# Feed-forward of a diffusion step: both halves of the down projection behind the first gate block, with the first tile's convolution taps between their additions

## The chip, the cores and the metric

The kernel runs on one core of one Trainium2 chip. The metric is the device time of one execution in microseconds, the median of several runs. Engines are named as in the profile: PE (TensorE matmuls), PEld (its weight loads), DVE (VectorE), ACT (ScalarE), POOL (GpSimd), SP (SyncE, which issues the weight transfers).

## The reference, cut to what matters

A trunk of two layers runs over 128 context tokens and 1024 latent tokens (a grid of 16 rows by 64), 1152 tokens in all, with D = 1024 features. Each layer has a mixer and then a gated feed-forward with a depthwise convolution. Only the second part is touched by the change:

```python
def conv_ffn(xn, w_in, conv_w, conv_b, w_out, rows):
    a, v = _split(xn @ w_in, (D_FF, D_FF))          # D_FF = 2816
    if rows is None:
        a = dwconv_seq(a, conv_w[1])                # context: 3 taps
    else:
        a = dwconv_grid(a, conv_w, rows)            # latents: 3x3 = 9 taps
    h = jax.nn.gelu(a + conv_b) * v
    return h @ w_out
```

All is float32. The kernel makes each product from three matmuls: operands are split into a high part (`wh`, `xh`, `hh`) and a low part (`wl`, `xl`, `hl`), and high times high, high times low and low times high are added in PSUM.

## The kernel before, in words

**Tiling.** Features lie on the partitions, tokens on the free axis, in three groups of 384 tokens (`tg(c)`). D_FF is cut into 22 tiles of 128 features, handled in 11 pairs (`FP`). Within a pair, `a0` and `a1` are the gate projections of the two tiles (the branch that is convolved), `v0` and `v1` the value projections of the same tiles. `d0` and `d1` are the two halves (512 output features each) of the down projection of the pair before. Each of these six is a block with its own weights, 128 x 1024 floats, and each is 72 matmuls.

**PE.** `ffn` (L1140) runs pair 0 without down projection, then a loop of 10 turns: a0, d0, a1, d1, v0, v1. In the first layer a piece of conditioning (`ada`, L793, 16 small pieces of work: 8 weight loads with 2-column matmuls) follows each of the four projections; the second layer has none. `project_all` (L780) writes the three PSUM banks `pj[0..2]`, one for each token group, after `pj_free`. `down_half` (L1094) makes 12 groups, one for each of 4 output tiles and 3 token groups, of 6 matmuls each. The groups go round the four PSUM banks `mb[0..3]`: group j waits on `mb_free` of its bank, that is for DVE's addition of group j - 4. d0 waits first for `hl_ready` of both tiles (L1097). `down_last` (L1111) does the last pair's two halves behind the loop.

**DVE.** `pair` (L2163) loads the taps' weights (`set_taps`), then for t = 0, 1 runs `down_half(t)` (L2130) and the taps of tile t. `down_half` adds each group's bank to the sum `y` in SBUF (L2141, PSUM and SBUF in, SBUF out), and after groups 3, 7 and 11 places one tap of tile t (`if j % 4 == 3: conv_tap(half, j // 4)`). The other nine taps of the tile follow the block in one piece. `conv_tap` (L2097): taps 0 to 8 work on the 1024 latents (the first is a multiplication at L2112, the others multiply-and-add at L2114, with `pad` and `cc` both in SBUF), taps 9 to 11 on the 128 context tokens. Each tap waits for its own end before DVE goes on. Tap 0 of a tile waits for `a_padded`, tap 11 sets `conv_done`. Behind both tiles come `value(0)` and `value(1)` (L2116: product with the values, then `hl` from `hh`). A `give` (L1749) adds and goes on without waiting; a `link` (L1744) waits.

**ACT.** `pair` (L1620): `pads` (L1590) copies the gate projection of a tile from PSUM into the padded tile and sets `a_padded`, for tile 0, then tile 1; then `gelu(0)`, `values(0)`, `gelu(1)`, `upper(0)`, `values(1)`, `upper(1)`. `gelu` waits for `conv_done`, `upper` (which makes `hh`) for DVE's product, `values` for the value projection, whose banks it frees.

**Weights.** SP loads each block into one of two raw buffers in the order of consumption, and in the first layer also the 512 KB of each `ada` piece into one single buffer, in a fixed pattern: `stream("ffn_b", FP - 1, "wawwawwawa")` (w: a block, a: an ada piece). A load of an ada piece waits until PE has used the piece before. `ffn_blocks` (L2305) lays the blocks out in DRAM in PE's order. POOL splits each block into `wh` and `wl` (`split`, L701: L706 and L708, two operations on 128 x 1024 in SBUF) as soon as PE has finished the block two places before it, which had the same buffers (`w_used`). The order is written out by hand; there is no planner.

Semaphore values are counted with a `Tally`, so that PE, DVE, ACT, SP and POOL must each go through the same blocks in the same order (`slot()` alternates between the two weight buffers).

Of the kernel before, what the change touches and what calls it, by code (L numbers as in the profile page):

```python
# [374 lines left out]
def build(nc, a):  # L375
# [10 lines left out]
    with ctx:  # L386
        def sem(name):
            return ctx.enter_context(nc.semaphore(name))
# [165 lines left out]
        w_used = [sem(f"w_used{s}") for s in range(2)]  # L554
# [165 lines left out]
        def _(pe):  # L720
            n = Tally()
            blocks = {"n": 0}
# [4 lines left out]
            def exact(out, w_hi_, w_lo_, x_hi_, x_lo_, start, stop):  # L727

                mm(out, w_hi_, x_hi_, start, False)
                mm(out, w_hi_, x_lo_, False, False)  # L730
                return mm(out, w_lo_, x_hi_, False, stop)

            def slot():
                blocks["n"] += 1
                return (blocks["n"] - 1) % 2
# [44 lines left out]
            def project_all(s):  # L780
                for c in range(3):
                    project(s, c)
# [10 lines left out]
            def ada(j):  # L793

                if j == 0:
                    claim(4)
                pe.wait_ge(ada_loaded, n.next(ada_loaded, 16))
                for k in range(KT):
                    last = mm(mb[4][:, 2 * j:2 * j + 2], ada_w[:, k * 128:(k + 1) * 128], cond[:, k, :], k == 0, k == KT - 1)
                last.then_inc(ada_used, 1)  # L800
# [293 lines left out]
            def down_half(half):  # L1094

                if half == 0:
                    pe.wait_ge(hl_ready, n.next(hl_ready, 2))  # L1097
                s = slot()
                pe.wait_ge(w_ready[s], n.next(w_ready[s]))
                for m in range(4):  # L1100
                    for c in range(3):
                        i = (3 * m + c) % 4
                        pe.wait_ge(mb_free[i], n.before(mb_free[i]))
                        n.next(mb_free[i])
                        g = slice(c * TG, (c + 1) * TG)
                        for t in range(2):
                            w = slice(t * 512 + m * 128, t * 512 + m * 128 + 128)
                            ins = exact(mb[i][:, 0:TG], wh[s][:, w], wl[s][:, w], hh[:, t, g], hl[:, t, g], t == 0, t == 1)
                        ins.then_inc(w_used[s] if m == 3 and c == 2 else mb_full[i], 1)
# [30 lines left out]
            def ffn(layer):  # L1140
                with_ada = layer == 0
                for j in range(4):
                    if j:
                        project_all(slot())
                    if with_ada:
                        ada(j)
                with n.loop(pe, f"pe.ffn{layer}", FP - 1):
                    for j in range(4):
                        project_all(slot())
                        if with_ada:  # L1150
                            ada(j)
                        if j < 2:
                            down_half(j)
                return down_last()


# [67 lines left out]
        def _(act):  # L1224
            n = Tally()
            blocks = {"n": 0}
# [12 lines left out]
            def slot():  # L1239
                blocks["n"] += 1  # L1240
                return (blocks["n"] - 1) % 2
# [348 lines left out]
            def pads(t, s):  # L1590

                for c in range(3):
                    job(s, c)
                    if c == 0:
                        fn(padc[t][:, 1:1 + CTX], pj[0][:, 0:CTX], COPY).then_inc(act_order, 1)
                        n.next(act_order)
                    lo = 0 if c == 0 else (c * TG - CTX) // GRID_W
                    hi = ((c + 1) * TG - CTX) // GRID_W
                    off = CTX if c == 0 else 0
                    fn(pad[t][:, 1 + lo:1 + hi, 1:1 + GRID_W],  # L1600
                       pj[c][:, off:TG].rearrange("p (r w) -> p r w", w=GRID_W), COPY).then_inc(pj_free[c], 1)
                    n.next(pj_free[c])
                fn(tick[:, :], eps[:, :], COPY).then_inc(a_padded, 1)
                act.wait_ge(a_padded, n.next(a_padded))
# [7 lines left out]
            def gelu(t):  # L1612
                act.wait_ge(conv_done, n.next(conv_done))
                fn(cc[t][:, :], cc[t][:, :], ACT.Gelu_apprx_tanh, bias=cw[:, t, 9:10]).then_inc(gelu_done, 1)
# [5 lines left out]
            def pair(with_down):  # L1620
                for t in range(2):
                    pads(t, slot())
                    if with_down:
                        n.next(w_used[slot()])
                gelu(0)
                values(0, slot())
                gelu(1)
                upper(0)
                values(1, slot())
                upper(1)  # L1630
# [108 lines left out]
        def _(dve):  # L1739
            n = Tally()  # L1740
            blocks = {"n": 0}
# [16 lines left out]
            def slot():  # L1758
                blocks["n"] += 1
                return (blocks["n"] - 1) % 2  # L1760
# [8 lines left out]
            def full(i):  # L1769
                dve.wait_ge(mb_full[i], n.next(mb_full[i]))  # L1770
# [326 lines left out]
            def conv_tap(t, tap):  # L2097

                grid = tap < 9
                i, j = (tap // 3, tap % 3) if grid else (1, tap - 9)  # L2100
                first = tap in (0, 9)
                if grid:
                    src = pad[t][:, i:i + ROWS, j:j + GRID_W]
                    dst = cc[t][:, CTX:T].rearrange("p (r w) -> p r w", w=GRID_W)
                else:
                    src, dst = padc[t][:, j:j + CTX], cc[t][:, 0:CTX]
                w = cw[:, t, 3 * i + j:3 * i + j + 1]
                done = conv_done if tap == 11 else dve_order
                if tap == 0:
                    dve.wait_ge(a_padded, n.next(a_padded))  # L2110
                if first:
                    link(v.tensor_scalar(dst, src, w, None, ALU.mult), done)  # L2112
                else:
                    link(v.scalar_tensor_tensor(dst, src, w, dst, ALU.mult, ALU.add), done)  # L2114
# [9 lines left out]
            def act_takes(s):  # L2124

                n.next(w_used[s])
                for c in range(2):
                    n.next(pj_full[c])

            def down_half(half):  # L2130

                s = slot()
                for m in range(4):
                    for c in range(3):
                        j = 3 * m + c
                        if j == 11:
                            dve.wait_ge(w_used[s], n.next(w_used[s]))
                        else:
                            full(j % 4)
                        dst = y[:, 4 * half + m, tg(c)]  # L2140
                        give(v.tensor_tensor(dst, dst, mb[j % 4][:, 0:TG], ALU.add), mb_free[j % 4])  # L2141
                        if j % 4 == 3:
                            conv_tap(half, j // 4)

            def down_last():
                slots = (slot(), slot())
# [15 lines left out]

            def pair(turn, with_down, column, saved=0):  # L2163
                set_taps(turn)
                for t in range(2):
                    act_takes(slot())
                    if with_down:
                        down_half(t)
                    for tap in range(3 if with_down else 0, 12):
                        conv_tap(t, tap)  # L2170
                if not with_down:
                    dve.wait_ge(x_saved, saved)
                    link(v.memset(y[:, :, :], 0.0))  # L2173
                for t in range(2):
                    act_takes(slot())
                    value(t)
                if column is not None:
                    conditioning(column)
# [126 lines left out]
def ffn_blocks(w_in, w_out):  # L2305

    def a_(t):
        return by_features(w_in[:, 128 * t:128 * t + 128])

    def v_(t):  # L2310
        return by_features(w_in[:, D_FF + 128 * t:D_FF + 128 * t + 128])

    def down(p):
        pair = w_out[256 * p:256 * p + 256].reshape(2, 128, 2, 512)
        return [pair[:, :, half].transpose(1, 0, 2).reshape(128, 1024) for half in range(2)]
    blocks = []
    for p in range(FP):
        halves = down(p - 1) if p else ()
        for t in range(2):
            blocks.append(a_(2 * p + t))  # L2320
            blocks += halves[t:t + 1]
        blocks += [v_(2 * p), v_(2 * p + 1)]
    return blocks + down(FP - 1)


# [70 lines left out]
```

## Time and profile before

| what | value |
|---|---|
| median of 3 runs | 3751.31 us (3750.95 to 3753.1) |
| the profiled execution's own time | 3756.85 us |
| its span | 3754.8 us |
| mean granted clock of TensorE | 0.937 of full speed |
| PE busy | 3391.4 us (90%) |
| DVE busy | 1936.1 us (52%) |
| ACT busy | 802.2 us (21%) |
| POOL busy | 954.3 us (25%) |
| loop of 10 turns, first layer | about 1108 to 1935 us |
| loop of 10 turns, second layer | about 2883 to 3667 us |

The profiled execution is one of its own, 5.5 us longer than the median of the three timed runs. Between the span and the time of the same execution lie 2.05 us. A turn of the loop in the second layer takes 77.4 or 78.9 us, in the first layer 82.7 us.

A timeline row gives the start in the span, the duration, the engine, the line, the operation, output and input by name, the shape, the count, and in brackets the idle time before it with what ended it. Matmuls overlap: one is shown with 0.34 us and the next starts 0.17 us later.

### The profile page before, as it was taken

How to read it: one execution, taken by the hardware profiler on the slowest of the kernel's cores; microseconds unless marked ns; L12 is line 12 of the kernel's file. 1: busy time of each engine (PE TensorE's matmuls, PEld its weight loads, DVE VectorE, ACT ScalarE, POOL GpSimd, SP SyncE). 2: the span in 40 equal slices, each digit the busy share in tenths (PEclk: the TensorE clock that was granted, in tenths of full speed). 3: DMA queues.
4: the chain of work that ended last, by engine and by line, in shares of the span. 5: the costliest groups of instructions: out<-in, count | busy, mean ns of one | idle time of the engine just before them, and what ended most of it. 6: DMA issues, size and time to landing. Idle time of an engine off the chain costs nothing. (4 is left out here: it accounts for less than half of the span.)

```text
span 3754.8 us, 49335 instructions
## 1 busy us (share of the span) xinstructions
PE 3391.4 (90%) x19579; PEld 3300.5 (88%) x19579; DVE 1936.1 (52%) x2395; ACT 802.2 (21%) x1557; POOL 954.3 (25%) x435
## 2 busy tenths in 40 slices
PE   8799989987899999999997897897888999999996
PEld 8788889987899999999997887786788999999995
DVE  1333332222376666655665242445147777677775
ACT  1333331112131111111113332333122111111110
POOL 1111111111223333233321211111212333334330
PEclk8899999988999999999998898998999999999998
DMA  4111111122321111111222001101230111111112
GB/s 163 41 49 57 57 54 54 66 71 79 113 73 63 56 67 56 67 60 68 73 73 86 31 26 36 43 25 36 86 123 30 40 39 45 39 39 39 39 39 101
DMA packets 86089, 225.58 MB, mean 60 GB/s; under 512 B 8000, under 2 KB 45120, under 8 KB 85872
## 3 DMA queue, kind: packets, MB, share of 16 engines
q1 hardware_dynamic: 44064, 163.16, 12.4%
q10 hardware_dynamic: 41936, 61.17, 4.7%
q8 instruction: 64, 1.05, 0.1%
q14 instruction: 25, 0.20, 0.0%
HBM read 193.89 MB, written 30.41 MB: 60 GB/s over the span
## 5 line engine op out<-in xcount | busy, mean ns | idle before, releaser
L725 PE MATMUL bank<-xh,wh 128*128 128x384 f32 x3888 | 1354.2, 348 | 94.1 <-DVE xl L2093 35.6
L725 PE MATMUL bank<-xl,wh 128*128 128x384 f32 x3888 | 1330.0, 342 | 0.0
L725 PE MATMUL bank<-xh,wl 128*128 128x384 f32 x3888 | 1328.3, 342 | 0.0
L706 POOL TENSOR_TENSOR wh<-raw,ones 128x1024 fp32r<-128x1024 f32 x206 | 408.0, 1981 | 2700.4 <-PE bank L725 1753.4
L725 PEld LDWEIGHTS bank<-xh,wh 128*128 128x128 f32 x3888 | 755.5, 194 | 123.3 <-issue 81.3
L725 PEld LDWEIGHTS bank<-xl,wh 128*128 128x128 f32 x3888 | 755.0, 194 | 0.5
L725 PEld LDWEIGHTS bank<-xh,wl 128*128 128x128 f32 x3888 | 752.9, 194 | 0.0
L2114 DVE SCALAR_TENSOR_TENSOR cc<-pad,cw,cc 128x1024 f32<-128x1024 f32 x352 | 597.4, 1697 | 9.7
L708 POOL TENSOR_TENSOR wl<-raw,wh 128x1024 fp32r<-128x1024 f32 x206 | 541.2, 2627 | 16.2
L725 PE MATMUL bank<-hh,wh 128*128 128x384 f32 x1056 | 370.9, 351 | 45.0 <-DVE y L2141 18.3
L2141 DVE TENSOR_TENSOR y<-y,bank 128x384 f32<-128x384 f32 x480 | 255.9, 553 | 300.9 <-PE bank L725 288.7
L725 PE MATMUL bank<-hl,wh 128*128 128x384 f32 x1056 | 365.8, 346 | 0.0
L725 PE MATMUL bank<-hh,wl 128*128 128x384 f32 x1056 | 365.7, 346 | 0.0
L725 PEld LDWEIGHTS bank<-hh,wh 128*128 128x128 f32 x1056 | 205.7, 195 | 52.5 <-DVE y L2141 24.8
L725 PEld LDWEIGHTS bank<-hl,wh 128*128 128x128 f32 x1056 | 205.7, 195 | 0.0
L725 PEld LDWEIGHTS bank<-hh,wl 128*128 128x128 f32 x1056 | 205.3, 194 | 0.0
L1257 ACT ACTIVATE vv<-bank 128x384 f32<-128x384 f32 x132 | 64.1, 489 | 548.1 <-PE bank L725 547.7
L725 PEld LDWEIGHTS bank<-cond,ada_w 128*128 128x128 f32 x1280 | 159.3, 199 | 13.7 <-DMA ada_w<-in_ada 13.7
L725 PE MATMUL bank<-cond,ada_w 128*128 128x2 f32 x1280 | 154.3, 251 | 13.3 <-DMA ada_w<-in_ada 13.3
L1782 DVE TENSOR_TENSOR diag<-bank,ident 128x384 f32<-128x384 f32 x24 | 13.4, 558 | 253.6 <-PE bank L725 253.3
L2120 DVE TENSOR_TENSOR cc<-cc,vv 128x1152 f32<-128x1152 f32 x44 | 72.2, 1640 | 135.5 <-ACT tick L1610 134.7
L725 PE MATMUL bank<-y 128*128 128x128 f32 x1152 | 141.0, 286 | 0.0
(233 smaller groups left out, 2771.5 us busy)
## 6 DMA issues: line engine op xcount, KB each, us to landing
raw<-in_w SPq DMA_DIRECT2D x206, 512.0 KB, 3.3
ada_w<-in_ada SPq DMA_DIRECT2D x80, 512.0 KB, 3.4
residual_scratch<-y ACTq DMA_DIRECT2D x9, 1536.0 KB, 5.8
xg<-residual_scratch ACTq DMA_DIRECT2D x9, 1536.0 KB, 7.8
xr<-mixer_scratch ACTq DMA_DIRECT2D x16, 576.0 KB, 3.8
front<-in_ada SPq DMA_DIRECT2D x16, 512.0 KB, 8.3
y<-in_x SPq DMA_DIRECT2D x1, 4608.0 KB, 19.6
mixer_scratch<-hout ACTq DMA_DIRECT2D x24, 192.0 KB, 1.9
```

The costliest lines, as they stand in the source:

```text
L706: nc.gpsimd.tensor_tensor(wh[s][:, :], raw[s][:, :], ones[:, 0:1].broadcast_to([128, 1024]), ALU.mult).then_inc(w_hi[s], 1)
L708: nc.gpsimd.tensor_tensor(wl[s][:, :], raw[s][:, :], wh[s][:, :].bitcast(f32), ALU.subtract).then_inc(w_ready[s], 1)
L725: return nc.tensor.matmul(out, lhsT, rhs, start=start, stop=stop)
L1257: fn(out, pj[c][0:out.shape[0], 0:TG], COPY, scale=scale).then_inc(pj_free[c], 1)
L1782: link(v.tensor_tensor(diag[:, :, :], g3(mb[GRAM_BANK[norm]][:, 0:TG]), chunk_row(ident[:, :], 3), ALU.mult))
L2114: link(v.scalar_tensor_tensor(dst, src, w, dst, ALU.mult, ALU.add), done)
L2120: give(v.tensor_tensor(cc[t][:, :], cc[t][:, :], vv[t][:, :], ALU.mult), prod_ready)
L2141: give(v.tensor_tensor(dst, dst, mb[j % 4][:, 0:TG], ALU.add), mb_free[j % 4])
```

## The change

The order of the blocks in a turn becomes a0, d0, d1, a1, v0, v1, on PE, in DVE's and ACT's counting and in the layout in DRAM. On DVE, tap n of tile 0 stands behind group 3n + 2 of d0 (taps 0 to 3), and taps 4 + 2n and 5 + 2n behind group 3n + 2 of d1 (taps 4 to 11). All twelve taps of tile 1 follow in one piece once the second gate block has been copied. SP's pattern, POOL's code, and the pair before the loop and the down projection behind it stay as they are.

```diff
@@ PE, ffn
                         project_all(slot())
                         if with_ada:
                             ada(j)
-                        if j < 2:
-                            down_half(j)
+                        if j == 0:
+                            down_half(0)
+                            down_half(1)
@@ ACT, pair
                 for t in range(2):
                     pads(t, slot())
-                    if with_down:
+                    if with_down and t == 0:
+                        n.next(w_used[slot()])
                         n.next(w_used[slot()])
@@ DVE, down_half
-            def down_half(half):
+            def down_half(half, between):
...
                         dst = y[:, 4 * half + m, tg(c)]
                         give(v.tensor_tensor(dst, dst, mb[j % 4][:, 0:TG], ALU.add), mb_free[j % 4])
-                        if j % 4 == 3:
-                            conv_tap(half, j // 4)
+                        if j % 3 == 2:
+                            between(j // 3)
@@ DVE, pair
                 set_taps(turn)
-                for t in range(2):
-                    act_takes(slot())
-                    if with_down:
-                        down_half(t)
-                    for tap in range(3 if with_down else 0, 12):
+                def taps(t, lo, hi):
+                    for tap in range(lo, hi):
                         conv_tap(t, tap)
+
+                act_takes(slot())
+                if with_down:
+                    down_half(0, lambda n_: taps(0, n_, n_ + 1))
+                    down_half(1, lambda n_: taps(0, 4 + 2 * n_, 6 + 2 * n_))
+                else:
+                    taps(0, 0, 12)
+                act_takes(slot())
+                taps(1, 0, 12)
@@ ffn_blocks
         halves = down(p - 1) if p else ()
-        for t in range(2):
-            blocks.append(a_(2 * p + t))
-            blocks += halves[t:t + 1]
-        blocks += [v_(2 * p), v_(2 * p + 1)]
+        blocks.append(a_(2 * p))
+        blocks += halves
+        blocks += [a_(2 * p + 1), v_(2 * p), v_(2 * p + 1)]
```

## Rows read from the trace of the kernel before

**Rows 1.** Who PE waited for, loop of the first layer (total us, times, longest).
```profile
PE bank L725 <- DVE hl L2122: 5.0, 1, 5.0
```

**Rows 2.** Who PE waited for, loop of the second layer.
```profile
PE bank L725 <- DVE y L2141: 18.3, 10, 1.8
```

**Rows 3.** Chain that ended last, second layer's loop: start us, us, what.
```profile
2926.59 58.85 PE bank L725 x336
2985.93 2.62 DVE cc L2114
2988.58 3.31 DVE cc L2114
...
3000.36 2.50 DVE cc L2114
3003.96 60.38 PE bank L725 x336
```

**Rows 4.** Stretches, second layer: length, busy PE, PEld, DVE, ACT, POOL; PEclk; DMA; GB/s.
```profile
3004.50:3007.50 3.00, 3.00 (x11) 3.00 (x10) 2.02 (x4) 0.08 (x1) 0.00 (x0) 0.50 0.34 131
...
3162.00:3165.00 3.00, 3.00 (x18) 3.00 (x18) 2.79 (x6) 0.39 (x1) 0.00 (x0) 1.00 0.39 153
```

**Rows 5.** Timeline of PE, second layer: first matmuls of blocks, and the one that waited.
```profile
2972.58 0.34 PE L725 MATMUL bank<-hh,wh 128*128 128x384 f32 x1
...
2985.26 0.34 PE L725 MATMUL bank<-xh,wh 128*128 128x384 f32 x1
...
3003.96 0.44 PE L725 MATMUL bank<-hh,wh 128*128 128x384 f32 x1 [1.83 <-DVE y L2141]
...
3039.01 0.33 PE L725 MATMUL bank<-xh,wh 128*128 128x384 f32 x1
...
3051.49 0.34 PE L725 MATMUL bank<-hh,wh 128*128 128x384 f32 x1
```

**Rows 6.** Timeline of POOL, second layer.
```profile
2985.57 1.90 POOL L706 TENSOR_TENSOR wh<-raw,ones 128x1024 fp32r<-128x1024 f32 x1 [8.36 <-PE bank L725]
2987.54 3.25 POOL L708 TENSOR_TENSOR wl<-raw,wh 128x1024 fp32r<-128x1024 f32 x1
...
3053.70 2.41 POOL L708 TENSOR_TENSOR wl<-raw,wh 128x1024 fp32r<-128x1024 f32 x1
```

**Rows 7.** Timeline of DVE, second layer.
```profile
2985.46 0.55 DVE L2141 TENSOR_TENSOR y<-y,bank 128x384 f32<-128x384 f32 x1 [0.50 <-PE bank L725]
...
3003.35 1.95 DVE L2141 TENSOR_TENSOR y<-y,bank 128x384 f32<-128x384 f32 x4
3005.22 0.75 DVE L2112 TENSOR_SCALAR cc<-pad,cw 128x1024 f32<-128x1024 f32 x1
3006.09 0.56 DVE L2141 TENSOR_TENSOR y<-y,bank 128x384 f32<-128x384 f32 x1
...
3010.49 1.28 DVE L2114 SCALAR_TENSOR_TENSOR cc<-pad,cw,cc 128x1024 f32<-128x1024 f32 x1
...
3029.14 2.89 DVE L2114 SCALAR_TENSOR_TENSOR cc<-padc,cw,cc 128x128 f32<-128x128 f32 x2
...
3053.81 0.55 DVE L2141 TENSOR_TENSOR y<-y,bank 128x384 f32<-128x384 f32 x1 [0.50 <-PE bank L725]
```

**Rows 8.** Timeline of ACT, second layer: values of v1, first two token groups.
```profile
3034.53 1.01 ACT L1257 ACTIVATE vv<-bank 128x384 f32<-128x384 f32 x2
```

**Rows 9.** Timeline of PE and DVE, first layer: an ada piece, additions of d1.
```profile
1561.08 1.84 PE L725 MATMUL bank<-cond,ada_w 128*128 128x2 f32 x16
...
1566.65 1.95 DVE L2141 TENSOR_TENSOR y<-y,bank 128x384 f32<-128x384 f32 x4
```

**Rows 10.** Timeline of SP and POOL, first layer: loads behind an ada piece, then the split.
```profile
1590.33 0.33 SPq L620 DMA_DIRECT2D ada_w<-in_ada  x1
1591.21 0.33 SPq L613 DMA_DIRECT2D raw<-in_w  x1
...
1595.98 1.89 POOL L706 TENSOR_TENSOR wh<-raw,ones 128x1024 fp32r<-128x1024 f32 x1 [14.69 <-DMA raw<-in_w]
1597.95 2.38 POOL L708 TENSOR_TENSOR wl<-raw,wh 128x1024 fp32r<-128x1024 f32 x1
```

## The prediction, made before the changed kernel ran

> **What bounds the kernel now.** I read first who PE waited for, once for each layer's loop. In the first layer's ten turns it waited once, 5.0 us, for the low part of h before the first down projection [rows 1]; nothing repeats. In the second layer it waited once in every turn, ten times 1.8 us, for an addition of DVE [rows 2]. The two loops differ in the ada pieces alone, so PE bounds both, and the second has a small stand that the first covers.
>
> The chain that ended last shows where that stand comes from [rows 3]: PE runs 336 matmuls, DVE runs the nine taps left of tile 0 (from 2985.93), and only then, at 3003.35, the first additions of d1 [rows 7]. By then PE has filled the four banks; its group 4 starts at 3003.96 instead of about 3001.9. Six blocks without a stand are four of 12.48 us (3039.01 to 3051.49) and two of 12.68 (2972.58 to 2985.26) [rows 5], 75.28 us; the turn from 2926.59 to 3003.96 took 77.37 [rows 3], so a stand costs 2.1 us. In the first layer the same additions come at 1566.65, when group 4 is due at about 1567.2: the ada piece of 1.7 us behind a1 is the cover [rows 9].
>
> The stand has a second price. The stretch behind it runs at a granted clock of 0.50, TensorE's 1.2 GHz level, in seven of the ten turns, as in the first row, and at 1.00 in three, as in the second [rows 4]. In the chain the same 336 matmuls then take 60.38 us instead of 58.85 [rows 3], 1.53 us.
>
> **What the change removes.** In the new order nothing that fills `mb` follows a long run of taps: behind d1 come a1, v0 and v1, which use `pj`. All ten old stands go: 10 x 2.1 = 21.0 us. The clock loss goes with them: 7 x 1.53 = 10.7 us. Together 31.7 us, all in the second layer. The first has nothing of this kind to give.
>
> **What it adds, step by step.** No instruction is added, but d0 and d1 now come back to back, in both layers, with tile 0's twelve taps between their additions: in d1, two behind every three groups. Three groups are 3 x 1.057 = 3.17 us of PE (12.68 / 12). Additions in a row start 0.465 us apart (four in 1.95, the last taking 0.55), a tap takes 1.28 and frees DVE 0.12 later [rows 7]. In d0 three additions and one tap are about 2.8 us, which fits; in d1 with two large taps about 4.15 us, which doesn't.
>
> Then POOL. At the end of each block it splits the weights of the block two places on: 0.31 us after d0's last matmul L706 starts for 1.90 us, then L708 [rows 6]. DVE's tap that starts at 2985.93 takes 2.62 us and the next 3.31 instead of 1.28 [rows 3]: the first ends 1.08 us after L706, the second 1.10 after L708, which itself took 3.25 instead of 2.41 because the first tap was in its way [rows 6]. They take turns. The additions, with one input in PSUM, keep 0.55 us beside an L708 that keeps 2.41 (3053.81 beside 3053.70) [rows 6, 7].
>
> The same happens in the new order between the halves. Times from d0's last matmul (2985.26 in the rows):
> - tap 3 (behind d0's last addition) starts at 0.67 and ends at 3.29, as the row at 2985.93;
> - d1's additions 0, 1, 2 from 3.42 on; tap 4 is ready at 4.8 but waits for L708, which ends at 5.53 as in the row; tap 4 ends at 6.63, tap 5 at 7.95;
> - addition 3 starts at 8.08. From its start to the matmul released is 0.61 (3003.35 to 3003.96) [rows 5, 7], so group 7 starts at 8.69; it was due at 7 x 1.057 = 7.40. A stand of 1.3 us;
> - additions 4 and 5, then taps 6 and 7, which end at 12.09; addition 6 from 12.21; group 10 starts at 12.82, due without any stand at 10.57. A second stand of about 0.9.
>
> The later taps are small or too late to hold a bank: nothing of d1 is left behind group 11. So the cost of a turn is 2.25 us and some 0.1 for starting again, 2.35 us, in all 20 turns: 47.0 us. The bounds: without POOL in the way, tap 3 ends at 1.95 and tap 5 at 6.4; addition 3 then frees group 7 at 7.2, on time, and only group 10 is about 0.75 late, 0.85 a turn (17 us). With POOL in the way of one more pair of taps, 3.35 us more on DVE [rows 3], it is 5.7 a turn (114 us); nothing puts a second split there, since POOL has one for each block end, 12.7 us apart. I take 2.35, since the collision is copied from rows with the same lead (split 0.31 behind the matmul, tap 0.67 behind it); for details I allow 2.0 to 2.8.
>
> The Trainium skill, page "SBUF — State Buffer", section "Who interferes with whom", gives this turn-taking as a rule that speaks against the change: a DVE instruction with two SBUF inputs and a GpSimd instruction that reads SBUF hold a shared pair of ports in turn, and the second "fully blocks". Taken word for word, a blocked tap would run its whole 1.28 us after POOL's end; the rows give 1.08 and 1.10 [rows 3, 6]. By the rule taps 3 and 4 would each be 0.2 us later, the cost 0.4 us a turn higher, 8 us in all; the sum goes by the rows.
>
> **The clock behind the new stands.** Old stands of 2.0 us brought the 1.2 GHz level seven times in ten; the ada pieces, 1.7 us of thin matmuls [rows 9], brought none in the first loop. The new stands are 1.3 and 0.9 us with 3.2 us of full work between: no loss taken, 0 to 1.53 us a turn kept.
>
> **Edits at nothing.** Tile 1's twelve taps start only when a1 is copied. By the same turn-taking with two splits they end about 7.4 us behind v0, against 5.5 now (3032.03, v0 ending at 3026.5) [rows 5, 7]. ACT's copies of v1 come 1.9 us later than 3034.53 [rows 8]; the first frees its bank about 2.1 us before the next a0 wants it (3039.01) [rows 5]. In the first layer ada pieces add room. `hl` is ready as now, as v1's end sets it. SP's pattern is unchanged while PE uses ada piece 1 later: v1's weights are queued behind piece 2, which waits for piece 1. From such a release to the split's end is 10 us (1590.33 to 1600.33) [rows 10], 11 with a tap in its way; v0 and piece 2 cover 14.2. If these covers failed, the excess would be paid in each turn. ACT's gelu(0) now stands behind the copies of a1 and needs 1.3 us before v0 is ready: hidden.
>
> **The sum.** The profiled execution: 3756.85 - 31.7 + 47.0 = 3772.2 us. The median of the runs lies 5.5 below that execution; the difference of +15.3 is put on the median: 3766.6, say 3767 us. A measurement of this kernel can tell about 0.2% (7.5 us) from no change. The cost at which nothing changes is 31.7 / 20 = 1.59 us a turn.
>
> **Rivals.**
> 1. Forecast, slower: 2.0 to 2.8 us a turn, +8 to +24, 3759 to 3775. Chance 0.70.
> 2. Clock: the new stands also bring the low level, in some or all turns. At seven in ten, 14 x 1.53 = 21 more, 3788; at all, 3798. For: no stand may be needed exactly as long as 2.0. Against: 1.7 us of thin work never did it. Chance 0.10.
> 3. Faster: POOL's split misses the first taps of d1, or the taps bear it better than in the rows, so that DVE keeps up to group 7 and only group 10 stands, 0.85 a turn: 17 - 31.7 = -15, 3736 us. It decides below 1.59 us, that is if tap 5 ends more than about 0.7 us earlier than I count. For: banks have slack of three groups. Against: split and tap have the same lead as at 2985. Chance 0.10.
> 4. Same: a stand of 1.2 to 2.0 us a turn, some of it made up, or SP's and DVE's small gaps shorter: within 7.5 us. Chance 0.10. That the change does not remove the old stands is hardly possible: no `mb` group follows the long run of taps.
>
> The range 3750 to 3788 holds the forecast, most of case 4 and the clock case up to seven in ten. Slower 0.80 (cases 1 and 2), same 0.10, faster 0.10.
>
> **What would show it.** In the profile after: PE waits for additions at L2141 some 40 times, two in a turn, in both layers, about 1.1 and 0.8 us each, where the first layer had none; tap durations of 2.6 and 3.3 us between the halves; turns of 77.6 us in the second layer without the 78.9, and of about 85 in the first instead of 82.7; clock 1.00 in both loops. The forecast is wrong if the first layer's turn stays under 84 us, if low clock stretches follow the new stands, or if a0 waits for ACT's copies of v1.

## The result and the profile after

The changed kernel takes 3767.93 us in the median of six runs, against 3752.2 us of the kernel before in six: a ratio of 1.0042, 95% interval 1.0029 to 1.0055. It is slower by 0.42%, which is small but clear of the noise; the forecast was 3767. A stand, here as in the prediction, is a stretch in which PE waits; a fall is one in which its granted clock is 0.50. The profiled execution took 3770.71 us with a span of 3768.7 us, 13.9 us over the span of before.

Who PE waited for, first in the loop of the first layer, then in that of the second (total us, times, longest us):

```profile
PE bank L725 <- DVE y L2143: 16.7, 20, 1.1
```
```profile
PE bank L725 <- DVE y L2143: 18.3, 20, 1.1
```

The first layer, where nothing repeated before [rows 1], now has two waits in each of its ten turns. The second had ten of 1.8 us [rows 2] and has twenty shorter ones, which come to the same 18.3 us. By this total alone the second layer would seem unchanged; it isn't, as the clock and the turns show.

The chain that ended last, second layer (start us, us, what). It answers to [rows 3]:

```profile
3009.79 2.62 DVE cc L2116
...
3014.01 1.75 DVE cc L2116
3015.79 1.30 DVE cc L2116
...
3021.93 64.99 PE bank L725 x372
...
3099.55 65.02 PE bank L725 x372
```

One turn is 3099.55 - 3021.93 = 77.62 us, and the pieces of 372 matmuls last 64.99 to 65.02 in all nine that the chain shows: no turn is longer than the next. Before, six of the nine pieces of 336 were 1.53 us longer than the other three. The stretches say why (length, busy PE, PEld, DVE, ACT, POOL, granted clock, DMA share, GB/s; first layer's loop, then the second's):

```profile
1085.00:1920.00 835.00, 817.33 (x4885) 810.84 (x4884) 499.64 (x539) 109.91 (x216) 282.86 (x120) 1.00 0.17 62
2930.00:3670.00 740.00, 721.70 (x4113) 715.33 (x4112) 526.40 (x509) 102.13 (x206) 273.43 (x114) 1.00 0.12 40
```

The clock stays at full speed, 2.4 GHz, through both, stands included. PE's timeline over one pass between the halves, from the first matmul of d1 (the rows answer to [rows 5]):

```profile
3009.12 0.34 PE L725 MATMUL bank<-hh,wh 128*128 128x384 f32 x1
...
3017.80 0.44 PE L725 MATMUL bank<-hh,wh 128*128 128x384 f32 x1 [1.13 <-DVE y L2143]
...
3021.93 0.44 PE L725 MATMUL bank<-hh,wh 128*128 128x384 f32 x1 [0.71 <-DVE y L2143]
```

POOL and DVE at the same place [rows 6, 7]:

```profile
3009.43 1.89 POOL L706 TENSOR_TENSOR wh<-raw,ones 128x1024 fp32r<-128x1024 f32 x1 [8.37 <-PE bank L725]
3011.40 3.27 POOL L708 TENSOR_TENSOR wl<-raw,wh 128x1024 fp32r<-128x1024 f32 x1
```
```profile
3009.79 2.61 DVE L2116 SCALAR_TENSOR_TENSOR cc<-pad,cw,cc 128x1024 f32<-128x1024 f32 x1
3012.53 1.48 DVE L2143 TENSOR_TENSOR y<-y,bank 128x384 f32<-128x384 f32 x3
3013.93 3.15 DVE L2116 SCALAR_TENSOR_TENSOR cc<-pad,cw,cc 128x1024 f32<-128x1024 f32 x2
3017.20 1.48 DVE L2143 TENSOR_TENSOR y<-y,bank 128x384 f32<-128x384 f32 x3
3018.60 2.60 DVE L2116 SCALAR_TENSOR_TENSOR cc<-pad,cw,cc 128x1024 f32<-128x1024 f32 x2
3021.32 1.49 DVE L2143 TENSOR_TENSOR y<-y,bank 128x384 f32<-128x384 f32 x3
```

Tap 3 starts 0.67 us behind d0's end and takes 2.61 us beside L706. Tap 4 is held to the end of L708 (3014.67), tap 5 is not held; both are in the row that ends at 3017.08. Addition 3 starts at 3017.20, group 7 at 3017.80. Where the two taps are not held (3018.60) they take 2.60 us, and the second wait is shorter.

**Where the time went.** The first addition of the loop's d0 and the first of `down_last` bound each loop here. These are DVE's rows in the kernel before, then in the changed one (first layer's pair, second layer's pair):

```profile
1123.74 0.55 DVE L2141 TENSOR_TENSOR y<-y,bank 128x384 f32<-128x384 f32 x1 [8.92 <-PE bank L725]
...
1942.54 0.56 DVE L2157 TENSOR_TENSOR y<-y,bank 128x384 f32<-128x384 f32 x1 [1.40 <-PE bank L725]
...
2896.46 0.56 DVE L2141 TENSOR_TENSOR y<-y,bank 128x384 f32<-128x384 f32 x1 [10.53 <-PE bank L725]
...
3676.55 0.56 DVE L2157 TENSOR_TENSOR y<-y,bank 128x384 f32<-128x384 f32 x1 [1.87 <-PE bank L725]
```
```profile
1126.30 0.55 DVE L2143 TENSOR_TENSOR y<-y,bank 128x384 f32<-128x384 f32 x1 [8.91 <-PE bank L725]
...
1964.34 0.56 DVE L2159 TENSOR_TENSOR y<-y,bank 128x384 f32<-128x384 f32 x1 [1.40 <-PE bank L725]
...
2920.07 0.56 DVE L2143 TENSOR_TENSOR y<-y,bank 128x384 f32<-128x384 f32 x1 [10.44 <-PE bank L725]
...
3691.96 0.55 DVE L2159 TENSOR_TENSOR y<-y,bank 128x384 f32<-128x384 f32 x1 [1.88 <-PE bank L725]
```

| between the two rows, us | before | after | difference | order alone (below) |
|---|---|---|---|---|
| first layer | 818.80 | 838.04 | +19.24 | 816.04 |
| second layer | 780.09 | 771.89 | -8.20 | 748.22 |
| all else in the span | 2155.91 | 2158.77 | +2.86 | 2156.04 |

The last column comes from the first experiment, in which PE waits for no addition in either loop. Against it the kernel before loses 2.8 us in the first layer and 31.9 in the second, the changed kernel 22.0 and 23.7.

### The profile page after: what moved, and what is told of

Same layout as the page of the kernel before. It is cut to its first block and busy times, and to the rows that moved or that the text cites. A ratio compares the mean times of both kernels' runs of the same rounds, so it can differ in the third digit from the quotient of the medians.

```text
span 3768.7 us, 49355 instructions
## 1 busy us (share of the span) xinstructions
PE 3389.5 (90%) x19579; PEld 3291.8 (87%) x19579; DVE 1880.7 (50%) x2395; ACT 801.8 (21%) x1557; POOL 953.1 (25%) x435
## 5 line engine op out<-in xcount | busy, mean ns | idle before, releaser
L706 POOL TENSOR_TENSOR wh<-raw,ones 128x1024 fp32r<-128x1024 f32 x206 | 402.9, 1956 | 2716.9 <-PE bank L725 1675.0
L708 POOL TENSOR_TENSOR wl<-raw,wh 128x1024 fp32r<-128x1024 f32 x206 | 545.1, 2646 | 16.2
L2143 DVE TENSOR_TENSOR y<-y,bank 128x384 f32<-128x384 f32 x480 | 247.2, 551 | 233.5 <-PE bank L725 219.7
L1596 ACT ACTIVATE padc<-bank 128x128 f32<-128x128 f32 x44 | 12.1, 276 | 689.3 <-PE bank L725 680.6
L725 PEld LDWEIGHTS bank<-y 128*128 128x128 f32 x1152 | 142.1, 205 | 0.0
```

The lines of the kernel that those rows point to most:

```text
L706: nc.gpsimd.tensor_tensor(wh[s][:, :], raw[s][:, :], ones[:, 0:1].broadcast_to([128, 1024]), ALU.mult).then_inc(w_hi[s], 1)
L708: nc.gpsimd.tensor_tensor(wl[s][:, :], raw[s][:, :], wh[s][:, :].bitcast(f32), ALU.subtract).then_inc(w_ready[s], 1)
L725: return nc.tensor.matmul(out, lhsT, rhs, start=start, stop=stop)
```

## The experiments

Seven kernels ran, in two sets, each set with the kernel before on the same chip. The chip of the first set gave it a median of 3749.17 us, the second 3752.42, so each result is read by its ratio.

**1. The new order alone**, with the old density of taps. Edit to the changed kernel:

```diff
-                        if j % 3 == 2:
-                            between(j // 3)
+                        if j % 4 == 3:
+                            between(j // 4)
...
                     down_half(0, lambda n_: taps(0, n_, n_ + 1))
-                    down_half(1, lambda n_: taps(0, 4 + 2 * n_, 6 + 2 * n_))
+                    down_half(1, lambda n_: taps(0, 3 + n_, 4 + n_))
+                    taps(0, 6, 12)
```

> The new block order with the old density of taps: one tap of tile 0 behind every fourth group of d0 and of d1 (taps 0 to 5), taps 6 to 11 behind d1. Theory (two large taps behind three groups are too dense, POOL's split makes it worse): group 7 of d1 needs nothing late, since addition 4 comes about 6.8 us behind d0 and group 8 is due at 8.5. No stand in either layer, no low clock: 32 us under the kernel before, about 3720. Rival A (the order itself is what costs, by late copies on ACT or late weights): stands remain, at or above the kernel before, 3752 or more. Rival B (the old stands would not have gone): 3752.

Measured: 3721.99 us, ratio 0.9923 (0.9902 to 0.9945). The theory holds, both rivals fall. Neither loop has a wait for an addition. The one wait that the window over the second layer shows is for `hl`, and it lies behind the ten turns: PE starts again at 3641.11, with the first matmul of `down_last`:

```profile
PE bank L725 <- DVE hl L2124: 6.7, 1, 6.7
```

The granted clock is 1.00 in both loops. By the medians the gain is 27 us (29 by the ratio), where I expected 32; the two loops of the profiled executions show 34.6. The profiled execution of the kernel before is a long one, 4.7 us over its median, so what the old stands cost in a usual run may be less than this one shows.

**2. The spacing alone**, in the old order. Edit to the kernel before:

```diff
-                        if j % 4 == 3:
-                            conv_tap(half, j // 4)
+                        if j % 3 == 2:
+                            conv_tap(half, j // 3)
...
-                    for tap in range(3 if with_down else 0, 12):
+                    for tap in range(4 if with_down else 0, 12):
```

> The old block order with only the spacing changed: taps behind groups 2, 5, 8 and 11 of each half, four instead of three, eight left in one piece. Theory: in the second layer the nine taps behind d0 ended 18 us behind it, held up by two splits; one tap fewer lets the context taps finish about 13 us behind d0, before a1's split holds them. Addition 0 of d1 is then on time, the stand and the low clock go: about 3720. Rival (only one tap's 1.3 us is gained): a stand of 0.8 us is left, ten turns, low clock gone: 3752 - 13 - 11 = 3728. Rival (nothing but the order can remove the stand): 3752.

Measured: 3717.72 us, ratio 0.991 (0.9889 to 0.9931). The theory holds; the rival that left 0.8 us a turn is out, since PE waits for no addition. The loops take 816.05 and 748.35 us, within 0.2 us of those of experiment 1, so neither order has a cost of its own. DVE and POOL around the taps left over in the second layer:

```profile
3004.66 11.23 DVE L2114 SCALAR_TENSOR_TENSOR cc<-pad,cw,cc 128x1024 f32<-128x1024 f32 x6
3015.93 0.29 DVE L2112 TENSOR_SCALAR cc<-padc,cw 128x128 f32<-128x128 f32 x1
3016.26 0.74 DVE L2114 SCALAR_TENSOR_TENSOR cc<-padc,cw,cc 128x128 f32<-128x128 f32 x2
```
```profile
3016.72 2.02 POOL L706 TENSOR_TENSOR wh<-raw,ones 128x1024 fp32r<-128x1024 f32 x1 [7.20 <-PE bank L725]
```

These rows are of tile 1, and the spacing is the same for both. The three context taps end at 3017.00, before the split that starts at 3016.72 can hold more than the last. In the chain of before the second of them alone took 2.50 us [rows 3]. One tap of 1.3 us moved up saves its own time and 3.7 us by which two held instructions were longer (1.81 us instead of 0.29, and 2.50 instead of 0.36). So each part of the change, done by itself, removes the old loss, and the two together make a new one.

**3. Three taps behind group 2**, a test of the clock. Edit to the changed kernel:

```diff
-                    down_half(1, lambda n_: taps(0, 4 + 2 * n_, 6 + 2 * n_))
+                    down_half(1, lambda n_: taps(0, (4, 7, 8, 10)[n_], (7, 8, 10, 12)[n_]))
```

> The changed kernel, but in d1 three taps behind group 2 (4 to 6), one behind group 5 (7), two each behind groups 8 and 11. One stand of 2.6 us at group 7 instead of 1.3 and 0.9. Theory on the clock (only a stand as long as the old 2.0 us brings the low level): most turns now show a granted clock of 0.5 behind the stand; at seven in ten 20 x 0.35 + 14 x 1.5 = 28 us over the changed kernel, 3796. Rival (the clock has nothing to do with the length of a single stand): clock 1.00 stays, 7 us over the changed kernel, 3775.

Measured: 3785.64 us, ratio 1.0087 (1.0062 to 1.0112), 0.0045 above the changed kernel's, about 17 us, with an uncertainty of some 10. The two loops of the profile are sharper: 845.41 and 782.77 us, 7.4 and 10.9 more than in the changed kernel, 18.3 together. The direction is the theory's and the amount lies between the two cases. One stand and the stretches behind two of them:

```profile
3030.20 0.63 PE L725 MATMUL bank<-hh,wh 128*128 128x384 f32 x1 [2.46 <-DVE y L2143]
```
```profile
3030.50:3033.50 3.00, 3.00 (x10) 3.00 (x10) 2.79 (x5) 0.00 (x0) 0.00 (x0) 0.50 0.00 0
3110.00:3113.00 3.00, 3.00 (x18) 3.00 (x18) 2.88 (x6) 0.00 (x0) 0.00 (x0) 1.00 0.00 0
```

The first falls to 1.2 GHz, the second doesn't. In the profile five turns of the second layer and two of the first fall, seven of twenty. At 1.5 us each that is 10.5, and the turns without a fall are 20 x 0.36 = 7 us longer (3187.71 - 3109.73 = 77.98 against 77.62): 17.5 us, near the 18.3 of the loops. The 14 turns of my expectation were too many. The edit also raises the two stands' sum in a turn, from 1.84 to 2.46 us, so the experiment doesn't tell whether the length of one stand counts or what two of them come to. The chain shows the turns:

```profile
3030.20 69.69 PE bank L725 x390
...
3109.73 68.16 PE bank L725 x390
...
3187.71 69.50 PE bank L725 x390
```

**4. One tap behind every third group of d1.** Edit to the changed kernel:

```diff
-                    down_half(1, lambda n_: taps(0, 4 + 2 * n_, 6 + 2 * n_))
+                    down_half(1, lambda n_: taps(0, 4 + n_, 5 + n_))
+                    taps(0, 8, 12)
```

> The changed kernel, but in d1 one tap behind every third group (4 to 7), taps 8 to 11 behind d1. Theory: tap 4 ends 6.63 us behind d0, addition 3 frees group 7 at 7.37, due at 7.40: no stand or one of a tenth or two, 3720 to 3724. Rival (the collision with the split alone makes the stands, whatever the number of taps): a stand near 1 us stays, 3740 or more.

Measured: 3717.29 us, ratio 0.9909 (0.9886 to 0.9931), a little under the expected range, and no wait for an addition in the loops. The collision is still there, and now costs next to nothing (the loops take 816.09 and 749.04 us, 0.05 and 0.8 over experiment 1):

```profile
2978.76 2.61 DVE L2116 SCALAR_TENSOR_TENSOR cc<-pad,cw,cc 128x1024 f32<-128x1024 f32 x1
2981.49 1.49 DVE L2143 TENSOR_TENSOR y<-y,bank 128x384 f32<-128x384 f32 x3
2982.89 1.84 DVE L2116 SCALAR_TENSOR_TENSOR cc<-pad,cw,cc 128x1024 f32<-128x1024 f32 x1
2984.85 1.48 DVE L2143 TENSOR_TENSOR y<-y,bank 128x384 f32<-128x384 f32 x3
```

Addition 3 starts 6.8 us behind d0's end instead of 8.1. Of the two taps the second is what the banks could not bear.

**5 and 6. A short split**, in the kernel before and in the changed one. Both split only 64 of the 1024 columns of each block after the second; the other columns of `wh` and `wl` keep old weights.

```diff
-            def split(s):
+            def split(s, w=1024):
...
-                nc.gpsimd.tensor_tensor(wh[s][:, :], raw[s][:, :], ones[:, 0:1].broadcast_to([128, 1024]), ALU.mult).then_inc(w_hi[s], 1)
+                nc.gpsimd.tensor_tensor(wh[s][:, 0:w], raw[s][:, 0:w], ones[:, 0:1].broadcast_to([128, w]), ALU.mult).then_inc(w_hi[s], 1)
...
-                nc.gpsimd.tensor_tensor(wl[s][:, :], raw[s][:, :], wh[s][:, :].bitcast(f32), ALU.subtract).then_inc(w_ready[s], 1)
+                nc.gpsimd.tensor_tensor(wl[s][:, 0:w], raw[s][:, 0:w], wh[s][:, 0:w].bitcast(f32), ALU.subtract).then_inc(w_ready[s], 1)
...
-                    split(s)
+                    split(s, 64)
```

> The kernel before, with POOL splitting only 64 of the 1024 columns of every block from the third on (the rest of wh and wl keeps old weights, so the products are not the reference's), which takes POOL out of DVE's way and leaves PE's, DVE's and ACT's instructions as they are. Theory (without POOL the nine taps behind d0 end about 10.9 us behind it): the old stands and the low clock go, 32 us under the kernel before, 3718 to 3722, or a little less if other parts of the kernel gain too. Rival (POOL plays no part in the old stands, DVE simply has too many taps): 3750.

> The changed kernel with the same short split (same part of the weights left old). Theory (of the 2.35 us a turn, 1.5 are POOL's and 0.85 are the density of the taps): group 7 is on time, group 10 stands about 0.75 us, 15 to 17 us over the short-split kernel before, about 3735. Rival (density alone makes the stands): 42 to 47 us over it, 3765. Rival (POOL alone makes them): no stand, equal to it, 3720.

Measured: 3678.56 us (ratio 0.9805, 0.9783 to 0.9826) and 3695.56 us (0.9847, 0.9819 to 0.9874). The level is 40 us lower than I expected, because other parts of the kernel gain from a short split too: the loops' own times are 814.24 and 745.95 us in the fifth, only 1.8 and 2.3 us under those of the order alone, and 1.8 and 2.0 of that is a shorter wait for `hl` ahead of `down_last` (3.19 and 4.75 us instead of 4.99 and 6.73). What tells the theories apart is the difference of the two. Of medians it is 17.0 us, but the runs of the sixth kernel lie 14 us apart; the loops of the profiles show 821.67 - 814.24 = 7.4 and 754.67 - 745.95 = 8.7, 16.1 together. The theory said 15 to 17. The rival of density alone (42 to 47) and that of POOL alone (0) are out. The taps of the changed kernel between the halves, with the short split, and PE's only wait there:

```profile
3022.81 1.41 DVE L2116 SCALAR_TENSOR_TENSOR cc<-pad,cw,cc 128x1024 f32<-128x1024 f32 x1
3024.35 1.71 DVE L2143 TENSOR_TENSOR y<-y,bank 128x384 f32<-128x384 f32 x3
3025.97 2.60 DVE L2116 SCALAR_TENSOR_TENSOR cc<-pad,cw,cc 128x1024 f32<-128x1024 f32 x2
3028.69 1.48 DVE L2143 TENSOR_TENSOR y<-y,bank 128x384 f32<-128x384 f32 x3
```
```profile
3033.42 0.45 PE L725 MATMUL bank<-hh,wh 128*128 128x384 f32 x1 [0.56 <-DVE y L2143]
```

Group 7 has no wait, group 10 has 0.56 us: of the 2.37 us a turn of the second layer 0.87 are the density's, somewhat over a third, and the other 1.50 POOL's.

**7. The changed kernel again**, without an edit.

> The changed kernel once more, on the same chip as the two with the short split: 16 us over the kernel before, granted clock 1.00 behind all its stands. If the low level behind a stand of 1.3 us were a matter of chance that the first profile missed, this profile would show it in some turns of the loops.

Measured: 3770.39 us, ratio 1.0044 (1.0027 to 1.006), as expected. Once more the chain's pieces of 372 matmuls are 64.99 to 65.02 us, and no stretch of either loop falls behind the new stands.

## Why the prediction was right

By its own steps:

- **The old stand and its price.** The second layer's loss was put at 31.7 us (21.0 for the stands, 10.7 for the clock). Against the order alone it is 780.09 - 748.22 = 31.9. Right for the profiled execution, and experiments 1, 2 and 5 each remove it in another way.
- **The chain between the halves.** Group 7 was forecast 8.69 us behind d0's end and starts at 3017.80 - 3009.12 = 8.68. Group 10 was forecast at 12.82 and starts at 12.81. Tap 4 ends 1.08 us behind L708, where the rows had 1.08 and 1.10. The turn of the second layer loses 2.37 us (23.7 in ten), forecast 2.35.
- **Two causes.** 0.85 of the 2.35 us a turn was the density and the rest POOL's. Experiment 6 gives 0.87 in the second layer and 0.74 in the first.
- **The clock.** No fall behind the new stands, in two profiles of the changed kernel. Experiment 3 makes one stand of 2.5 us out of the two, and the fall comes back. The old stand (a wait of 1.83 us [rows 5]) and one of 2.46 bring it in some turns, 1.13 and 0.71 in none. That it is the length of the single stand that counts is not shown.
- **Edits at nothing.** In the second layer tile 1's taps end 7.7 us behind v0 (forecast 7.4), and ACT frees the first bank 1.9 us before a0 (forecast 2.1):

```profile
3056.03 0.74 DVE L2116 SCALAR_TENSOR_TENSOR cc<-padc,cw,cc 128x128 f32<-128x128 f32 x2
```
```profile
3059.26 0.85 ACT L1258 ACTIVATE vv<-bank 128x384 f32<-128x384 f32 x2
```
```profile
3061.59 0.33 PE L725 MATMUL bank<-xh,wh 128*128 128x384 f32 x1
```

  PE waits neither for these copies nor for weights in the loops of experiment 1, which has the same order.

**What was off.** In the first layer the change costs 19.2 us, where the sum had 23.5. Two terms: the new stands are 2.20 us a turn instead of 2.35, and "the first has nothing of this kind to give" is not quite true. Its group 4 started at 1567.26, where 1567.09 was due by the matmul before it (1566.91 and 0.175), and each turn of it lost 0.28 us (2.8 in ten). The view of waits does not show so short a wait, since it lies under the end of the matmul before. The sum for both loops is then +11.0 instead of +15.3.

Three readings were wrong without weight in the sum. The first layer's wait of 5.0 us for `hl` [rows 1] is not in the ten turns but behind them: PE starts again at 1940.14, with the first matmul of `down_last`. From 2985.93 DVE runs ten taps of tile 0, tap 2 behind group 11 and the nine that are left. And of the durations named as signs, 2.6 and 3.3 us between the halves, the second does not fit the prediction's own list: three additions stand before tap 4, so it is held for 0.7 us only and takes 1.83.

The medians are nevertheless 15.7 us apart. In the profiled executions 2.9 us more lie outside the loops, 2.56 of it ahead of the first loop, where no instruction's work was changed. The trace shows where the largest step lies. At 670 us ACT's instructions come 0.9 us earlier in the changed kernel, at 760 us they come 3.1 later, and the granted clock between is lower (the same columns as above; before, then after):

```profile
650.00:780.00 130.00, 122.46 (x800) 121.46 (x799) 31.21 (x70) 22.86 (x52) 27.20 (x13) 0.97 0.19 64
```
```profile
650.00:780.00 130.00, 121.86 (x770) 120.85 (x770) 31.19 (x70) 21.74 (x48) 25.60 (x12) 0.93 0.18 62
```

It is 0.93 in all five profiles with the changed order and the whole split, 0.96 in experiment 2; why it differs was not settled. The two kernels with a short split, at 1.00 both in this stretch, also reach the first d0 2.8 us apart, so this is not the only place where some us can come or go. The whole outside the loops is 2151.5 us in experiment 4 and 2159.1 in experiment 7, both built on the changed kernel. The last 1.9 us lie in the profiled executions: that of the kernel before is 4.7 us over its median, that of the changed one 2.8. That forecast and result agree within 1 us is thus partly luck: 4.3 us too much in the loops, 2.9 us that nobody foresaw outside them, and 1.9 by which the two profiled executions stand differently to their medians.

## What to carry to other kernels

When a short wait is moved, look at what now stands close together on the engine that drains the banks: per group of matmuls, additions and fillers must fit with their held durations, not with their free ones. An instruction of another engine that is released by the same event (here POOL's split at each block's end) fell on the same instructions in every turn, so its collision could be copied from a row with the same lead. Spread a long run of fillers one by one and leave the last ones for a block that doesn't use those banks: the versions that do so (experiments 2 and 4) are 0.9% faster than the kernel before and 1.3% faster than the change.

## What was not expected of the hardware

- A split in their way cost the small context taps as much as the large ones: 3.7 us on the first two of them against 3.4 on two large ones [rows 3], and one of 0.36 us took 2.50. What was won in experiment 2 by moving one tap of 1.3 us up was a whole stand of 2.1 us with the clock's fall behind it.
- Two stands of 1.1 and 0.7 us with 3 us of work between cost no clock; one stand of 2.5 us cost 1.5 us more in seven of twenty turns, less often than the old stand (a wait of 1.83 us) did in the second layer before (seven of ten). Why some turns are spared was not settled.
- In the first layer of the changed kernel DVE goes from a tap to the next addition in 0.03 or 0.04 us in 40 of 70 cases; in the other 30, in its second layer, and in both layers of the kernel before and of experiment 1 it takes 0.12 or 0.13 (once 0.22). One place in each layer:

```profile
1132.05 1.28 DVE L2116 SCALAR_TENSOR_TENSOR cc<-pad,cw,cc 128x1024 f32<-128x1024 f32 x1
1133.37 1.02 DVE L2143 TENSOR_TENSOR y<-y,bank 128x384 f32<-128x384 f32 x2
...
3003.45 1.28 DVE L2116 SCALAR_TENSOR_TENSOR cc<-pad,cw,cc 128x1024 f32<-128x1024 f32 x1
3004.85 1.02 DVE L2143 TENSOR_TENSOR y<-y,bank 128x384 f32<-128x384 f32 x2
```

  The code is the same, and the cause was not settled. Behind tap 7 it makes 0.10 of the 0.15 us a turn by which the first layer's new stands are shorter; the rest is tap 3, which takes 2.55 us there and 2.61 in the second layer.
